# Experts' products by column halves, with weight tiles of 16 KB of neighbouring rows per partition

### What does this kernel compute?

```python
weights = jax.nn.softmax(top_val, axis=-1)         # top 4 of 32 logits
...
def expert_block(args):
    tok, e = args                                    # the tokens of one block, its expert
    gu = x_pad[tok] @ w_gu[e] + b_gu[e]              # 1024 -> 2048
    gate = jnp.minimum(gu[:, 0::2], SWIGLU_LIMIT)
    up = jnp.clip(gu[:, 1::2], -SWIGLU_LIMIT, SWIGLU_LIMIT)
    act = (up + 1.0) * (gate * jax.nn.sigmoid(SWIGLU_ALPHA * gate))
    return act @ w_dn[e] + b_dn[e]                   # 1024 -> 1024
...
y = jnp.zeros((n_tok + 1, d), hn.dtype).at[slot_tok].add(y_slots.reshape(n_slots, d) * slot_w[:, None])
...
h = h + g2[:, None, :] * channel_mixer(modulate(rms_norm(h, norm2_w[l]), sh2, sc2), *moe_w)
return rms_norm(h, final_norm_w)
```

### What was edited?

A weight tile puts 16 KB of neighbouring rows of the matrix in one partition: two rows of w_gu, four of w_dn. The two halves of TensorE's columns now take the same slice of k and different output columns: for gate-up, groups of four columns in turn go to the one half and the other. So no halves are to be added: flip turns the rows with plain transposes, the down product fills one bank instead of two, and y_hi and y_lo are half as long. The scatter multiplies 64 rows at a time and goes on adding in four banks of PSUM that stay open for the whole loop (they begin with the bias product); y_acc and its additions are gone. The gather reads every other column of its weights, as the order of the rows wants. Clamps and activations work on twice the size, in two steps instead of four. The order of the down tile's rows and of the bias columns follows.

```diff
+        gu_ps = bank[0:2]
+        dn_ps = bank[2]
+        turn_ps = bank[3]
+        acc = bank[4:8]
+        gather_ps = gu_ps[1]
+        flip_ps = [bank[3], gu_ps[0]]
...
             def load_expert_tile(j, e):
                 if j < GU:
-                    dst, w, first, count = ring_gu[:, j], w_gu, GU_K * j, GU_K
+                    dst, w, nth, count = ring_gu[:, j], w_gu, j, GU_K
                 else:
-                    dst, w, first, count = ring_dn[:, j - GU], w_dn, DN_K * (j - GU), DN_K
-                sp.dma_start(dst, w[0][bass.ds(e, 1)].rearrange("e (k p) n -> p (e k) n", p=P)
-                             [:, first:first + count, :]).then_inc(landed[j], 16)
+                    dst, w, nth, count = ring_dn[:, j - GU], w_dn, j - GU, DN_K
+                sp.dma_start(dst.rearrange("p c n -> p (c n)"),
+                             w[0][bass.ds(e, 1)].rearrange("e (t p c) n -> p (e t) (c n)", p=P, c=count)
+                             [:, nth, :]).then_inc(landed[j], 16)
...
-                            for n in range(GU):
+                            for n in range(2):
                                 rows(n)
-                            for n in range(GU):
-                                sigmoid(n)
+                            sigmoid(0)
                             act.wait_ge(gathered, i + 2)
                             xs_out()
+                            sigmoid(1)
...
-                                dve.wait_ge(folded, i4 + n + 1)
-                                b = gu_b[:, n % 2]
-                                dve.tensor_tensor(b, side[n % 2][:, 0:4 * TOK].rearrange("p (f t) -> p f t", f=4),
-                                                  bias_items[:, 4 * n:4 * n + 4, bass.ds(i, 1)].broadcast_to([P, 4, TOK]),
+                                dve.wait_ge(flipped, i2 + n + 1)
+                                b = gu_b[:, n]
+                                dve.tensor_tensor(b.rearrange("p q (h t) -> p (q h) t", h=2),
+                                                  flip_ps[n][:, :].rearrange("p (f t) -> p f t", f=8),
+                                                  bias_items[:, 8 * n:8 * n + 8, bass.ds(i, 1)].broadcast_to([P, 8, TOK]),
                                                   ALU.add).then_inc(biased, 1)
-                                dve.wait_ge(biased, i4 + n + 1)
-                                dve.tensor_scalar(gu_c[:, n % 2, 0:2, :], b[:, 0:2, :], LIMIT, None, ALU.min)\
+                                dve.wait_ge(biased, i2 + n + 1)
+                                dve.tensor_scalar(gu_c[:, n, 0:2, :], b[:, 0:2, :], LIMIT, None, ALU.min)\
                                     .then_inc(gate_c, 1)
-                                dve.tensor_scalar(gu_c[:, n % 2, 2:4, :], b[:, 2:4, :], LIMIT, -LIMIT, ALU.min, ALU.max)\
+                                dve.tensor_scalar(gu_c[:, n, 2:4, :], b[:, 2:4, :], LIMIT, -LIMIT, ALU.min, ALU.max)\
                                     .then_inc(up_c, 1)
 
                             def activate(n):
 
-                                dve.wait_ge(sig_done, i4 + n + 1)
-                                dve.tensor_tensor(gated[:, n % 2], gu_c[:, n % 2, 0:2, :], sig[:, n % 2], ALU.mult)\
+                                dve.wait_ge(sig_done, i2 + n + 1)
+                                dve.tensor_tensor(gated[:, n], gu_c[:, n, 0:2, :], sig[:, n], ALU.mult)\
                                     .then_inc(gated_s, 1)
-                                dve.wait_ge(gated_s, i4 + n + 1)
-                                dve.wait_ge(up_c, i4 + n + 1)
-                                dve.scalar_tensor_tensor(out=act_st[:, 2 * n:2 * n + 2, :], in0=gu_c[:, n % 2, 2:4, :],
-                                                         scalar=1.0, in1=gated[:, n % 2], op0=ALU.add, op1=ALU.mult)\
-                                    .then_inc(act_ready, 1)
-
-                            for h in range(DN):
-                                dve.wait_ge(yhi_s[h], i + 1)
-                                y_second(h)
-                            for n in range(4):
-                                dve.wait_ge(scattered, i4 + n + 1)
-                                add_out(n)
+                                dve.wait_ge(gated_s, i2 + n + 1)
+                                dve.wait_ge(up_c, i2 + n + 1)
+                                dve.scalar_tensor_tensor(out=act_st[:, 4 * n:4 * n + 4, :].rearrange("p (f h) t -> p f (h t)", f=2),
+                                                         in0=gu_c[:, n, 2:4, :], scalar=1.0, in1=gated[:, n],
+                                                         op0=ALU.add, op1=ALU.mult).then_inc(act_ready, 1)
+
+                            dve.wait_ge(yhi_s, i + 1)
+                            y_second()
...
-            dve.wait_ge(acc_done, n_out + 4)
             for t in range(2):
                 for h in range(2):
                     cols = slice(h * NT, (h + 1) * NT)
-                    dve.tensor_tensor(fin_y[:, t, cols], y_acc[:, t, cols], g2_bc[:, cols], ALU.mult)\
+                    dve.wait_ge(scattered, 2 * t + h + 1)
+                    dve.tensor_tensor(fin_y[:, t, cols], acc[2 * t + h][:, :], g2_bc[:, cols], ALU.mult)\
...
-                            ins = pe.matmul(gather_ps[:, k * TOK:(k + 1) * TOK], hn2_parts[:, t, part, k * P:(k + 1) * P],
+                            ins = pe.matmul(gather_ps[:, k * TOK:(k + 1) * TOK], hn2_parts[:, t, part, k // 2 * 2 * P + k % 2:(k // 2 + 1) * 2 * P:2],
                                             pick[:, t, 0:TOK], start=(t == 0 and part == 0),
                                             stop=(t == 1 and part == 2))
                 ins.then_inc(gathered, 1)
 
-            def scatter():
-                for n in range(4):
-                    t, h = n // 2, n % 2
+            def scatter(last):
+                for t in range(2):
                     for part, src in enumerate((y_hi, y_lo)):
-                        ins = pe.matmul(out_ps[n][:, :], put[:, t * P:(t + 1) * P], src[:, h * NT:(h + 1) * NT],
-                                        start=(part == 0), stop=(part == 1))
-                    ins.then_inc(scattered, 1)
+                        for h in range(2):
+                            rows = slice(h * TOK, (h + 1) * TOK)
+                            ins = pe.matmul(acc[2 * t + h][:, :], put[rows, t * P:(t + 1) * P], src[rows, :],
+                                            start=False, stop=(last and part == 1), skip_group_check=True)
+                            if last and part == 1:
+                                ins.then_inc(scattered, 1)
...
-                pe.matmul(out_ps[n][:, :], routeT[:, 1, t * P:(t + 1) * P], bdn_rows[:, h * NT:(h + 1) * NT],
-                          start=True, stop=True).then_inc(bdn_full, 1)
+                pe.matmul(acc[n][:, :], routeT[:, 1, t * P:(t + 1) * P], bdn_rows[:, h * NT:(h + 1) * NT],
+                          start=True, stop=False, skip_group_check=True)
...
-                                for n in range(GU):
+                                for n in range(2):
                                     for c in range(GU_K):
-                                        ins = pe.matmul(gu_ps[n][c * TOK:(c + 1) * TOK, :], xs[:, GU_K * j + c, :],
-                                                        ring_gu[:, j, c, n * NT:(n + 1) * NT], start=(j == 0),
-                                                        stop=(j == GU - 1), skip_group_check=True)
-                                        if j == GU - 1:
-                                            ins.then_inc(gu_full, 1)
-                                        elif n == GU - 1:
-                                            ins.then_inc(used[j], 1)
-
-                            def fold_rows(n):
-
-                                pe.wait_ge(rows_out, i4 + n + 1)
-                                if n >= 2:
-                                    pe.wait_ge(biased, i4 + n - 1)
-                                for part in range(4):
-                                    first = 2 * P * (2 * n + part % 2) + part // 2
-                                    ins = pe.matmul(side[n % 2][:, part * TOK:(part + 1) * TOK],
-                                                    gu_rows[:, first:first + 2 * P - 1:2], fold[:, :],
-                                                    start=True, stop=True)
-                                ins.then_inc(folded, 1)
+                                        for h in range(2):
+                                            cols = ring_gu[:, j, c, n * HALF:(n + 1) * HALF]
+                                            ins = pe.matmul(gu_ps[n][h * TOK:(h + 1) * TOK, :], xs[:, GU_K * j + c, :],
+                                                            cols.rearrange("p (a b) -> p a b", b=8)[:, :, 4 * h:4 * h + 4],
+                                                            start=(j == 0 and c == 0),
```

(141 more changed lines are left out.)

13 lines of the change are left out of this document (2 added, 11 removed).

### Where does the old version spend its time?

The page is one execution under the profiler, slowest core; times in us unless marked ns, Lnnn a source line. Parts: engine busy times, 40 slices in busy tenths (PEclk is TensorE's granted clock), DMA queues, the critical chain, the costliest instruction groups (busy, mean ns, idle before and its releaser), DMA issues.

```text
span 1295.3 us, 20035 instructions
## 1 busy us (share of the span) xinstructions
PE 1233.2 (95%) x7437; PEld 620.9 (48%) x7437; DVE 456.0 (35%) x1225; ACT 255.4 (20%) x532; POOL 25.4 (2%) x66
## 2 busy tenths in 40 slices
PE   5899999979999999999999999999999999999995
PEld 2455677464444444554444444444444444444443
DVE  1455334333333333343333333333333333333335
ACT  0313101121121112221221111122221121111113
POOL 2200001000000000000000000000000000000000
PEclk9999899958999999999999999999999999999998
DMA  9985653616999999999999999999999999999993
GB/s 315 324 323 188 221 195 109 211 64 242 397 417 417 417 417 418 419 417 418 418 418 418 418 419 417 417 417 417 417 418 418 418 418 418 418 417 418 418 417 150
DMA packets 94432, 467.38 MB, mean 361 GB/s; under 512 B 4032, under 2 KB 4096, under 8 KB 60464
## 3 DMA queue, kind: packets, MB, share of 16 engines
q1 hardware_dynamic: 92560, 460.87, 88.6%
q0 software_dynamic: 1856, 6.28, 1.6%
HBM read 466.09 MB, written 1.05 MB: 361 GB/s over the span
## 4 chain that ended last, share of the span: by engine, by line
PE 53%; DMA 42%; SPq 2%; DVE 1%; issue 1%; ACT 1%; DVEq 0%
DMA ring_gu<-in_w_gu_dram 40%; PE bank L1476 20%; PE bank L1173 9%; PE bank L1502 7%; PE bank L1491 4%; PE bank L1298 3%; PE bank L1426 2%; DMA ring<-in_w_ada_dram 2%; PE bank L1417 2%; SPq L429 1%; SPq L425 1%; PE bank L1457 1%; PE bank L1436 1%; PE bank L1214 1%; PE bank L1332 0%
## 5 line engine op out<-in xcount | busy, mean ns | idle before, releaser
L1476 PE MATMUL bank<-ring_gu,xs 128*64 128x512 f32 x2112 | 480.5, 599 | 18.6 <-DMA ring_gu<-in_w_gu_dram 14.1
L1476 PEld LDWEIGHTS bank<-ring_gu,xs 128*64 128x64 f32 x2112 | 144.6, 137 | 305.2 <-issue 264.5
L1502 PE MATMUL bank<-ring_dn,act_st 128*64 128x512 f32 x1056 | 233.9, 595 | 0.0
L1491 PEld LDWEIGHTS bank<-fold,gu_rows 128*128 128x128 f32 x1056 | 126.9, 196 | 26.8 <-ACT gu_rows L562 26.8
L1502 PEld LDWEIGHTS bank<-ring_dn,act_st 128*64 128x64 f32 x1056 | 72.9, 137 | 133.6 <-issue 122.5
L1491 PE MATMUL bank<-fold,gu_rows 128*128 128x64 f32 x1056 | 131.4, 283 | 0.0
L1073 DVE SCALAR_TENSOR_TENSOR y_lo<-bank,slot_w,y_hi 128x512 fp32r<-128x512 f32 x68 | 51.0, 751 | 193.5 <-ACT y_hi L666 190.0
L1079 DVE TENSOR_TENSOR y_acc<-bank,y_acc 128x512 f32<-128x512 f32 x136 | 84.4, 683 | 89.4 <-PE bank L1426 89.4
L1101 DVE TENSOR_TENSOR gu_b<-bank,bias_items 128x256 f32<-128x256 f32 x132 | 55.6, 421 | 140.8 <-PE bank L1491 135.9
L1062 DVE TENSOR_SCALAR pick<-slot_no,item_pos 128x128 bf16<-128x128 f32 x68 | 19.1, 281 | 225.3 <-PE bank L1526 225.3
L562 ACT ACTIVATE put<-bank 128x256 fp32r<-128x256 f32 x33 | 12.7, 383 | 417.9 <-PE bank L1526 417.9
(11 more groups left out here) (252 smaller groups left out, 759.7 us busy)
## 6 DMA issues: line engine op xcount, KB each, us to landing
ring_gu<-in_w_gu_dram SPq DMA_DIRECT2D x132, 2048.0 KB, 24.0
ring_dn<-in_w_dn_dram SPq DMA_DIRECT2D x66, 2048.0 KB, 22.4
ring<-in_w_ada_dram SPq DMA_DIRECT2D x12, 2048.0 KB, 19.7
ring<-in_w_in_dram SPq DMA_DIRECT2D x6, 2048.0 KB, 14.0
ring<-in_w_out_dram SPq DMA_DIRECT2D x2, 2048.0 KB, 7.9
ada_bias<-in_b_ada_dram POOLq DMA_DIRECT2D x8, 256.0 KB, 5.8
ada_bias<-in_b_ada_dram POOLq DMA_DIRECT2D x1, 1024.0 KB, 8.9
norm_bc<-in_norm_w_dram POOLq DMA_DIRECT2D x2, 512.0 KB, 10.0
```

Of the source, the lines that this page charges most:

```text
L1476: ins = pe.matmul(gu_ps[n][c * TOK:(c + 1) * TOK, :], xs[:, GU_K * j + c, :], ring_gu[:, j, c, n * NT:(n + 1) * NT], start=(j == 0), stop= ...
L1491: ins = pe.matmul(side[n % 2][:, part * TOK:(part + 1) * TOK], gu_rows[:, first:first + 2 * P - 1:2], fold[:, :], start=True, stop=True)
L1502: ins = pe.matmul(dn_ps[h][c * TOK:(c + 1) * TOK, :], act_st[:, k, :], ring_dn[:, k // DN_K, k % DN_K, h * NT:(h + 1) * NT], start=(n == 0 ...
```

### How fast was the old version?

| | before |
|---|---|
| median of 3 runs | 1297.05 us (1296.57 to 1299.06) |
| the profiled execution, its own time | 1297.0 us |
| its span in the profile | 1295.3 us |
| PE busy, share of the span | 1233.2 us, 95% |
| DVE busy | 456.0 us, 35% |
| ACT busy | 255.4 us, 20% |
| HBM read | 466.09 MB |
| chain that ended last, by engine | PE 53%; DMA 42% |
| its largest part by line | DMA ring_gu<-in_w_gu_dram 40% |

### What was predicted before the run?

The weight stream was taken as the bound, TensorE close behind. Packets 8 us plus the end 5 us made 13 us, or 5 us if packets cost nothing; forecast 1286 us, range 1271 to 1297 us.

### What happened to the run time?

Faster: a run takes 2.3% less time than it did.

The kernel after takes 1267.05 us (median of 4 runs, 1265.2 to 1268.56) against 1297.07 us before (1296.57 to 1299.06), a ratio of 0.9766, 95% interval 0.9747 to 0.9785.

A forecast was written before the change was run, and what follows sets the result against it.

The forecast's parts named there:

- What bounds the kernel: Experts' loop: the weight stream bounds at 30.1 us an item, TensorE close behind; TensorE's own saving stays hidden.
- the cost per packet: Weight stream: halving packets again saves 0.02 us on four tiles, 0.07 on two; 0.24 us an item, 8 us in all.
- What lies beside the stream: After the last item: 2.7 us from four y_acc additions, some 2 us from half the y work and less TensorE lag.
- TensorE's slack: Experts' loop: TensorE's waits for tiles, 14.1 us over all 33 items, leave it 0.4 us an item.
- The fears: Gate-up matmuls (L1476): slower operand reads, at half as slow again 7 us more an item, about 1410 us; chance of slower 0.16.
- the gather was to take up to twice as long: Gather: weights read with a stride, so its 1.6 us (54.3 us in all) may nearly double.
- the 1 us less that was forecast: Scatter: working in pairs of row halves, it may lose 1 us of TensorE time.

### Why was the prediction right in kind and too small?

The forecast was 1286 us, 11 us less than before, in a range of 1271 to 1297 us. It came out at 1267.05 us, 30 us less.

**What bounds the kernel: right.** It was said that the weight stream sets the pace in the experts' loop and hides what TensorE saves there. With the old loads put back into the changed kernel, all compute as changed, it took 1292.5 us against 1297.3, so the compute alone was worth 4.8 us, though TensorE, where it waits for no tile, had become 2.07 us faster an item.

**The main cause of the result** is that the weight tiles arrive in packets of 16 KB instead of 8 and 4 KB. The stream went from 418 to 429 GB/s and the item from 30.11 to 29.36 us, 24 us over 32 items. Three runs show it. The old loads in the changed kernel cost 25.4 us of the gain. The new loads alone, in the kernel before, take it from 1297.3 to 1274.5 us. And the same neighbouring rows written in packets of 8 and 4 KB took 1291.7 us, so it is the packets and not the addresses in HBM, and not the traffic that left SBUF either.

**The step that failed: the cost per packet, sized at 8 us over the loop, measured at 24 us.** The forecast took the difference between the down tiles (4 KB packets) and the gate-up tiles (8 KB) in the trace of before, found 415 and 419 GB/s, and made 0.24 us an item of it. The idea was right. The windows were in the wrong place: they were laid from the moment at which a wait for a gate-up tile ended, 720.5 us. Here is that stretch of the kernel before again, in shorter windows (from:to, length, busy times, PEclk, DMA share, GB/s):

```profile
716.50:720.50 4.00, 3.30 (x20) 1.26 (x17) 0.54 (x3) 0.45 (x2) 0.00 (x0) 1.00 1.01 412
720.50:724.50 4.00, 4.00 (x20) 1.48 (x20) 0.45 (x2) 2.06 (x4) 0.00 (x0) 1.00 1.03 410
724.50:728.50 4.00, 4.00 (x52) 4.00 (x52) 2.85 (x12) 1.14 (x4) 0.00 (x0) 1.00 1.02 410
728.50:732.50 4.00, 4.00 (x50) 1.95 (x47) 2.08 (x9) 0.91 (x3) 0.00 (x0) 1.00 1.03 428
...
736.50:740.50 4.00, 4.00 (x19) 1.42 (x16) 1.42 (x2) 0.69 (x1) 0.00 (x0) 1.00 1.01 422
```

The slow stretch begins inside the first of these windows and is over at 728.5 us. The wait for the last gate-up tile ended, at 720.5 us, some 2 to 3 us after the rate had gone over to that of the down tiles, and the windows mixed the two kinds. Laid by the rate, one item earlier, they give:

```profile
688.20:698.40 10.20, 9.50 (x81) 6.08 (x76) 3.85 (x16) 3.65 (x9) 0.00 (x0) 1.00 1.03 410
698.40:718.30 19.90, 19.83 (x120) 7.74 (x117) 6.07 (x15) 2.29 (x5) 0.00 (x0) 1.00 1.01 422
```

With 410 and 422 GB/s a tile of 2 MB takes 5.115 against 4.970 us, and two of the one and four of the other fill the item's 30.11 us. That is 0.145 us for 16 more packets on each of the 16 DMA engines, 9.1 ns a packet. One GB/s in either rate moves this by 0.7 ns, and other items show 408 to 410 and 422 to 423 GB/s. The whole change removes 80 packets per engine and item and saves 0.75 us, 9.4 ns a packet. At 9.1 ns the forecast would have been 0.73 us an item, 23 us in the loop.

The form of the forecast, one price per packet, holds: with only the down tiles back in 4 KB packets (48 of the 80) the item took 29.82 us, where 9.4 ns a packet gives 29.81, and the kernel 1283.0 us.

**What lies beside the stream: near in sum, wrong in parts, and in part luck.** It was forecast that 5 us come from the end of the kernel. The compute alone was worth 4.8 us (3 to 6 us by the interval), but the traces show only 2.6 to 2.7 us of it after the last landing; where the rest lies is open. Half of the 2.6 us comes from the shorter way from the last gate-up tile to the end of the down product (16.1 us before, 14.9 us after), the other half from the additions to y_acc, whose 2.5 us are gone. They did not come back whole: before its last stage VectorE waits for fin_n, the weights of the final norm, whose load of 3.7 us is issued only when the last down product is done. It landed at 1255.37 us, 0.9 us after the last scatter.

**TensorE's slack: too small by more than half, with little effect.** It was put at 0.4 us an item, from the sum of its waits spread over all items. In the first items it waits for no tile and takes 29.03 us, so the slack was 30.11 - 29.03 = 1.08 us an item; it starts with six tiles in hand and waits only in the last 20 items. With the new loads alone TensorE was the bound, at 29.02 us an item, and the kernel took 1274.5 us: its experts' loop took 2.7 us more than in the changed kernel (938.1 against 935.4 us), where TensorE needs only 26.96 us an item when it waits for no tile. That fits the two parts, which alone are worth 22.8 and 4.8 us, 27.6 us in sum, and together 30 us.

**The fears: none came true.** The kernel was to be slower if TensorE read its moving operand more slowly in groups of four columns, and the gather was to take up to twice as long. Reading the moving operand in groups of four columns left the gate-up matmul at 601 ns (599 before). The gather's matmuls, whose weights are now read from every other column, take 54.3 us as before. The Trainium skill, TensorE: Matmul & The Clock Gate, section Weight-path perf modes — Fast Weight Load (FWL) and DoubleRow, states that the fast load of a full 128-column weight that isn't float32 also works on strided columns; the loads of these weights, 99 ns each after and 100 ns before, agree. The scatter's eight matmuls went from 2.05 to 1.13 us, close to the 1 us less that was forecast.

### What carries over to other kernels?

Where a weight stream is the bound, count its packets, not only its bytes: let each partition take as many neighbouring bytes as its tile has room for, and pay for it by a new order of the contraction, which cost nothing here, as what feeds it could be ordered alike. Before pricing this from a trace, find the stretch of each kind of transfer by its rate in short windows and not by when a wait for it ended. And take the pace of the second engine from a stretch where it waits for nothing: its waits spread over all items gave 0.4 us of slack here, that stretch 1.08 us.

### What did the runs show of the hardware?

In this stream a packet costs some 9.4 ns of its DMA engine's time beside its bytes, and does so even at 4 and 8 KB: the item lost 0.75 us with 80 fewer packets per engine (30.11 to 29.36 us). With the down tiles in packets of 4 KB and the gate-up tiles in 16 KB the kernel took 1283.0 us, with the gate-up tiles in 8 KB too 1292.5 us, so going from 8 to 16 KB there was still worth 9.5 us. What in a packet takes the time, no run shows.

An estimate from this: an item's 12.58 MB are 48 packets per engine after the change, 0.45 us of the 29.36 us; without them it would be 28.91 us, 435 GB/s. The Trainium skill, DMA: Bandwidth & Descriptors, section Where 436 GB/s comes from, puts the ceiling of the 16 ports at 435.2 GB/s. The measured 429 GB/s lie 1.4% under it, so by this estimate larger packets would have little more to give; no run tried them.

Eight matmuls with 64 rows of weights each, on the two halves of the rows in turn, took 1.13 us where eight with 128 rows took 2.05 us, though a single one took no less (443 against 419 ns with y_hi): the two halves run side by side.
